# Two blocks of single experts at the end of the line, and the second routed table loaded while they run

### What is the reference?

```python
def run_block(args):
    xblk, e = args
    hid = jax.nn.silu(xblk @ w1[e]) * (xblk @ w3[e])
    return hid @ w2[e]
...
routed = jnp.zeros((T, Dm), F32).at[tok_buf].add(yb.reshape(cap, Dm).astype(F32) * w_buf[:, None])
shared = (jax.nn.silu(t @ ws1) * (t @ ws3)) @ ws2
return (routed + shared.astype(F32)).astype(h.dtype).reshape(B, L, Dm)
...
x = x + gt_f * moe(h, w_router, router_bias, w1, w3, w2, ws1, ws3, ws2)
...
y_prompt = rmsnorm(xp, g_final)
y_sample = rmsnorm(xs, g_final)
```

### What was edited?

The last two groups that hold one expert of four quarters are taken out of the order and put at the end, so that the last two blocks (55 and 56) each hold one expert, and both write into the first table. The last block that writes into the second table is then block 54 (it was 56). SyncE loads the second table and the shared rows of the samples as soon as scatter 54 has landed. VectorE adds the shared rows into the second table's tiles behind its last block, and the tail loads the first table only, each tile on a semaphore of its own. The tables move to other columns of `W`. The line still has 57 blocks and 64 experts, but the other 55 blocks now stand in the order that `even_order` gives for them alone.

```diff
-GROUPS = even_order(groups())
+MADE = groups()
+CLOSING = [x for x in MADE if len(x) == 1 and RANKS[x[0]] == 4][-2:]
+GROUPS = even_order([x for x in MADE if x not in CLOSING]) + CLOSING
...
-ODD_FIRST = min(n // 4 for n, (x, _) in enumerate(QUARTERS) if TABLE_OF[x])
+ODD_UNITS = [n // 4 for n, (x, _) in enumerate(QUARTERS) if TABLE_OF[x]]
+ODD_FIRST, ODD_LAST = min(ODD_UNITS), max(ODD_UNITS)
...
+            sp.wait_ge(y_done, ODD_LAST + 1)
+            sp.wait_ge(scattered[ODD_LAST % 2], 16 * (ODD_LAST // 2 + 1))
+            for i in range(EARLY, TP + EARLY):
+                sp.dma_start(odd_t[i % TP], acc_rows[TABLE + P * (i % TP):TABLE + P * (i % TP) + P, :]).then_inc(odd_in, 16)
+            sp.dma_start(odd_s, in_pieces(acc_rows[TABLE + SEQ:TABLE + TOKENS, :])).then_inc(odd_in, 16)
+            sp.dma_start(sh_s, in_pieces(shared_rows[SEQ:TOKENS, :])).then_inc(odd_in, 16)
...
-            sp.dma_start(acc_s, in_pieces(acc_rows[SEQ:TOKENS, :])).then_inc(sample_in, 16)
-            sp.dma_start(odd_s, in_pieces(acc_rows[TABLE + SEQ:TABLE + TOKENS, :])).then_inc(sample_in, 16)
-            sp.dma_start(sh_s, in_pieces(shared_rows[SEQ:TOKENS, :])).then_inc(sample_in, 16)
             for i in range(TP):
                 sp.dma_start(acc_t[i], acc_rows[P * i:P * i + P, :]).then_inc(acc_in[i], 16)
-                sp.dma_start(odd_t[i], acc_rows[TABLE + P * i:TABLE + P * i + P, :]).then_inc(acc_in[i], 16)
+                if i == 0:
+                    sp.dma_start(acc_s, in_pieces(acc_rows[SEQ:TOKENS, :])).then_inc(sample_in, 16)
...
             dve.wait_ge(x2_in, 16 * (2 + TP - EARLY))
-            dve.wait_ge(sample_in, 16 * 21)
+            dve.wait_ge(odd_in, odd_there)
+            for i in range(EARLY, TP):
+                link(v.tensor_tensor(odd_t[i], odd_t[i], shared_t[i - EARLY], ALU.add))
+            link(v.tensor_tensor(odd_s, odd_s, sh_s, ALU.add))
+            dve.wait_ge(sample_in, 16 * 19)
             link(v.tensor_tensor(acc_s, acc_s, odd_s, ALU.add))
-            link(v.tensor_tensor(acc_s, acc_s, sh_s, ALU.add))
...
             for i in range(TP):
                 dve.wait_ge(acc_in[i], acc_there[i])
-                ins = v.tensor_tensor(acc_t[i], acc_t[i], odd_t[i], ALU.add)
-                if i >= EARLY:
-                    link(ins)
-                    ins = v.tensor_tensor(acc_t[i], acc_t[i], shared_t[i - EARLY], ALU.add)
-                ins.then_inc(x3_ready, 1)
+                v.tensor_tensor(acc_t[i], acc_t[i], odd_t[i], ALU.add).then_inc(x3_ready, 1)
...
-                pool.indirect_dma_start(acc_rows, bass.IndirectOffsetOnAxis(ap=at, axis=0), y_sbs[x % 2], None,
-                                        bounds_check=2 * TABLE - 1, oob_is_err=False,
+                rows = 2 * TABLE if x <= ODD_LAST else TABLE
+                pool.indirect_dma_start(acc_rows[0:rows, :], bass.IndirectOffsetOnAxis(ap=at, axis=0), y_sbs[x % 2], None,
+                                        bounds_check=rows - 1, oob_is_err=False,
                                         compute_op=ALU.add).then_inc(scattered[x % 2], 16)
```

More of the change, by code:

```diff
@@ L96 @@
 USE = tuple(SLOT[:s + 1].count(SLOT[s]) for s in range(NE))
+assert {SLOT[NE - 4], SLOT[NE - 3]} == {1, 2} and max(LAST[NE - 4], LAST[NE - 3]) <= ODD_LAST
 CAPS = tuple(32 * sum(x == s for x, _ in QUARTERS) for s in range(NE))
@@ L178, in build @@
         ring_in = [sem(f"ring_in{r}") for r in range(RING + 1)]
-        acc_in = [win_in[0], win_in[1]] + [win_in[2 + i // 2] for i in range(TP - 2)]
-        acc_there = [16 + 32, 16 + 32] + [16 + 64] * (TP - 2)
+        acc_in = win_in[0:5] + ada_in[0:3]
+        acc_there = [16 + 16] * 5 + [96 + 16] * 3
+        odd_in, odd_there = sh_in[0], 16 * GROUP + 16 * (TP + 2)
         rows_summed = win_in[5]
@@ L241, in build @@
         shared_t = [shw[:, D * i:D * i + D] for i in range(TP - EARLY)]
[L242 to L246, removed]
+        odd_t = [W[:, D * (TP - EARLY + i):D * (TP - EARLY + i) + D] for i in range(TP)]
+        odd_s, sh_s, acc_s = (W[:, D * (2 * TP - EARLY) + SW * x:D * (2 * TP - EARLY) + SW * x + SW] for x in range(3))
+        acc_t = [W[:, 3 * WE + D * i:3 * WE + D * i + D] for i in range(TP)]
         ident = sb("ident", [P, P])
@@ L2070, in _ @@
                         pool.sem_inc(pool_free, 1)
-                        pool.indirect_dma_start(acc_rows, bass.IndirectOffsetOnAxis(ap=slot_cur, axis=0), y_sbs[0], None,
-                                                bounds_check=2 * TABLE - 1, oob_is_err=False,
+                        pool.indirect_dma_start(acc_rows[0:TABLE, :], bass.IndirectOffsetOnAxis(ap=slot_cur, axis=0), y_sbs[0], None,
+                                                bounds_check=TABLE - 1, oob_is_err=False,
                                                 compute_op=ALU.add).then_inc(scattered[0], 16)
```

### Where does the old version spend its time?

One profiled execution on the slowest core, in us unless ns is written; L12 is line 12 of the kernel. 1 busy time (PEld: TensorE's weight loads), 2 busy tenths in 40 slices (PEclk: granted clock), 3 DMA queues, 4 the chain that ended last, 5 costly groups with the idle time before them and its releaser, 6 DMA issues.

```text
span 1492.8 us, 17311 instructions
## 1 busy us (share of the span) xinstructions
PE 1332.8 (89%) x5804; PEld 607.4 (41%) x5804; DVE 851.3 (57%) x2135; ACT 207.2 (14%) x347; POOL 441.3 (30%) x379
## 2 busy tenths in 40 slices
PE   4888999999989999889999988999979999989950
PEld 2444454545454554455543332433323333333410
DVE  1047686989888898997353432443424444333427
ACT  1121213222231313232000000000000000000003
POOL 0000210212111112214345453454434544454410
PEclk8999999999999999999999999999989999998985
DMA  9987311111211101711799998999989999999968
GB/s 331 329 325 284 127 57 45 57 60 43 74 58 45 34 28 45 231 66 57 294 377 377 373 373 322 392 371 375 372 325 372 380 362 364 360 378 347 360 170 328
DMA packets 95099, 360.79 MB, mean 242 GB/s; under 512 B 18253, under 2 KB 32561, under 8 KB 70319
## 3 DMA queue, kind: packets, MB, share of 16 engines
q1 hardware_dynamic: 72903, 304.63, 52.8%
q0 software_dynamic: 20944, 50.89, 13.3%
q10 hardware_dynamic: 1168, 4.23, 0.7%
HBM read 316.07 MB, written 60.10 MB: 252 GB/s over the span
## 4 chain that ended last, share of the span: by engine, by line
PE 46%; DVE 20%; DMA 18%; issue 9%; SPq 4%; ACT 2%; POOL 2%; POOLq 0%; DVEq 0%; ACTq 0%
PE U L1022 16%; PE U L734 9%; PE R L1038 8%; DVE cv L1433 7%; PE R L828 6%; DMA acc_rows<-W,kT 6%; DMA acc_rows<-xr,kT 5%; DMA W<-h_rows,q_r 3%; SPq L443 2%; PE X L781 2%; DMA W<-in_w_ada 2%; PE R L698 1%; DMA front<-h_rows,q_r 1%; PE T L1028 1%; DMA list_tab<-list_val,list_row 1%
## 5 line engine op out<-in xcount | busy, mean ns | idle before, releaser
L734 PE MATMUL U<-W,front 128*128 128x512 f32 x768 | 342.9, 600 | 1.2 <-issue 1.2
L1433 DVE SCALAR_TENSOR_TENSOR cv<-win,cw,cv 128x128 f32<-128x128 f32 x960 | 256.6, 345 | 1.4
L1022 PE MATMUL U<-W,front 128*32 128x512 f32 (+2 forms) x1056 | 204.2, 616 | 24.9 <-issue 24.9
L1022 PE MATMUL U<-W,cat 128*32 128x512 f32 (+2 forms) x848 | 208.8, 616 | 7.7 <-issue 7.7
L734 PEld LDWEIGHTS U<-W,front 128*128 128x128 f32 x768 | 144.9, 194 | 167.6 <-issue 167.6
L1038 PE MATMUL R<-W,glu 128*32 128x512 f32 (+2 forms) x952 | 208.9, 596 | 1.3 <-DVE glu L1752 1.3
L2017 POOL DMA_INDIRECT W<-h_rows,q_r x116 | 117.3, 1011 | 47.9 <-issue 34.8
L1739 DVE STREAM_TRANSPOSE front<-front 128x1024 f32<-128x1024 f32 x28 | 57.2, 2043 | 126.8 <-DMA front<-h_rows,q_r 126.8
L1022 PEld LDWEIGHTS U<-W,front 128*32 128x32 f32 (+2 forms) x1056 | 70.3, 132 | 137.9 <-issue 136.3
L1022 PEld LDWEIGHTS U<-W,cat 128*32 128x32 f32 (+2 forms) x848 | 77.6, 145 | 118.4 <-issue 117.4
L1739 DVE STREAM_TRANSPOSE cat<-W 128x1024 f32<-128x1024 f32 x29 | 59.2, 2040 | 116.1 <-DMA W<-h_rows,q_r 116.1
(11 more groups left out here) (365 smaller groups left out, 1203.6 us busy)
## 6 DMA issues: line engine op xcount, KB each, us to landing
W<-in_w SPq DMA_DIRECT2D x192, 1024.0 KB, 17.6
W<-in_w_ada SPq DMA_DIRECT2D x24, 1024.0 KB, 9.3
W<-in_w_in SPq DMA_DIRECT2D x6, 2048.0 KB, 19.9
W<-acc_rows SPq DMA_DIRECT2D x16, 512.0 KB, 10.5
front<-in_x_prompt SPq DMA_DIRECT2D x8, 512.0 KB
W<-in_w_out SPq DMA_DIRECT2D x1, 4096.0 KB, 17.3
xr<-in_x_prompt SPq DMA_DIRECT2D x8, 512.0 KB, 4.0
acc_rows<-xr SPq DMA_DIRECT2D x8, 512.0 KB, 3.4
```

The source lines that it names most:

```text
L734: last = mm(U[BANK[g]][:, :], hT[:, k, :], w_in[:, k, 512 * g:512 * g + 512], start=k == 0, stop=k == KT - 1)
L1022: last = mm(U[1][cols, :], xgT[z][:, k, cols], w13[:, :, k, :], start=k == 0, stop=k == KT - 1)
L1433: ins = v.scalar_tensor_tensor(cv[:, c, :], win[:, c, w:w + P], cw[:, c, w:w + 1], cv[:, c, :], ALU.mult, ALU.add)
```

### How fast was the old version?

| | before |
|---|---|
| three runs, us | 1491.52, 1496.18, 1497.22 |
| profiled execution, us | 1494.6 |
| its span, us | 1492.8 |
| mean granted TensorE clock | 0.955 |
| PE busy | 1332.8 us (89%) |
| DVE busy | 851.3 us (57%) |
| POOL busy | 441.3 us (30%) |
| HBM traffic | 252 GB/s over the span |

### What was expected?

It took PE and the DMA engines as nearly level in the line, and loads and VectorE as what is left behind the last scatter. Sum: 1496 - 10 (tail) + 13 (added waits) = 1499 us, range 1482 to 1517 us.

### Faster or slower?

The edit cost 1.0% of the run time.

| | before | after |
|---|---|---|
| median of 7 runs, us | 1498.92 (1491.52 to 1500.24) | 1508.57 (1506.54 to 1516.25) |
| ratio, 95% interval | | 1.0102 (1.0079 to 1.0125) |
| span of the profiled execution, us | 1492.8 | 1511.9 |
| PE busy, us | 1332.8 | 1340.3 |

The change made the kernel about 1% slower. Runs of one kernel scatter, beside the first three experiments even in two groups some 7 us apart, so the profiled executions (19.1 us apart), the medians (9.7 us, a quotient of 1.0064) and the ratio (1.0102, some 15 us) give the loss in different sizes. The traces are used for where the time is, the ratios for how much it is, and the size of the loss is known no better than 10 to 15 us.

What follows compares the result with a forecast made beforehand.

Steps and rivals of the forecast that it cites:

- The added waits: In the line of experts: PE waits longer for weights because the other experts are needed sooner, put at 13 us.
- The upper bound of 17 us: In the line: two more experts needed by blocks 49 and 50, 8.5 us each at 371 GB/s, up to 17 us.
- Distance as the mechanism: In the line: expert 59 takes a slot freed by block 48 for block 50; no distance before was under three.
- The rate of the DMA engines: In the line: PE busy 36.92 of 40 us with a DMA share of 1.03 at 371 GB/s, so nearly level.
- The tail without the second table: Behind the last scatter: tiles wait for their own 0.5 MB, then eight adds and norms; about 12 us less.
- The first tile's add: In the tail: it waits only for its tile's own 0.5 MB, estimated at some 5 us.
- The five adds of the shared rows: On VectorE: these adds go ahead of the last scatter, leaving some 21 us of adds and norms to the end.
- What the early load costs: Before the tail: the early 4 MB run beside scatter 55, for which scatter 56 waits; 2 us given back.
- The way to the other side: In the line: the ring hides most of the new order, 3 us added, 1489 us; faster by over 0.5% had chance 0.28.

Runs made afterwards that it cites:

- the first three experiments: New order alone on the kernel before, 1518.15 us; the change with wider slot distances, 1495.74 us; the change with the fifth ring slot used until the last four experts, 1502.76 us.

### Why the prediction came out as it did

The main cause of the measured outcome is the order of the blocks ahead of the two that were put at the end: it gives more experts a slot of the weight ring that is freed too late. With the new order alone, and both tables still loaded behind the last scatter, the kernel was 1.85% slower than before (1.0143 to 1.0227); with the whole change it was 1.02% slower by the ratio and 0.64% by the medians (1498.92 to 1508.57 us). PE's waits for weights grew from 32.6 to 49.7 us, and the line of blocks, from the first block's scaling to the last one's, from 671.5 to 691.5 us, while the tail behind it shrank by 6.2.

The forecast was 1499 us, from a tail 10 us shorter and a line 13 us longer, with 1482 to 1517 as the range. The time was inside it, and the way was right: a gain at the end that the line eats up. But the forecast was a loss of 3 us, and 10 to 15 were measured; that this lies inside is owed to the width of the range. Both terms were off on the hopeful side.

- **The added waits, put at 13 us.** This is the step that was mis-sized most. The line grew by 20.0 us: 17.1 us of waits, and some 3 us in which PE was slower (the granted clock from 800 to 1380 us was 0.96, before 0.97). The upper bound of 17 us had counted two experts more at one place, by the rate of the DMA engines. The waits came along the whole line, most of them in eight blocks at 6 to 11 us, and not as two experts once. Such a bound counts bytes, where the trace shows deadlines. Call the distance of an expert the number of blocks from the one that frees its slot to the one that needs it. The last third of its weights, w2, is issued when the freeing block has ended; it then has no time at distance 2 and one block's time (10.9 us) at distance 3, where the median load took 18.6 us to land.
- **Distance as the mechanism.** That an expert now takes a slot freed two blocks ahead was named, and held: block 50 waited 4.4 us for w2, which was issued at 1380.19, half a microsecond before PE was free for it. But two blocks, not one, had such an expert (21 and 50), and the eleven at distance 3 (before nine) were not counted. Those two blocks took 12.7 us over the usual block, more than half of what the line lost. With another order of the same blocks, with ten at distance 3 and none at 2, the line was 10.0 us shorter and the same change took 1.0016 of the time before (0.9991 to 1.0041). With the one slot of block 50 freed earlier, the wait there was gone. A step that was not named: block 50's first matmuls read w1 and w3, which had landed at 1375.7, before PE was free. They waited for w2 because one semaphore counts all three loads.
- **The rate of the DMA engines.** It was argued that PE and the DMA engines are nearly level, and without that most of the waits are not there. With half of each expert's w2 left unloaded, one sixth of the weights' bytes, the waits fell to 9.7 us in the change and 2.7 in the kernel before, and the change's lag from 1.02% to 0.42%.
- **The tail without the second table, put at -12 us.** Right in size: from the landing of the last scatter to the end it is 30.4 us instead of 41.5. The first tile's add starts 4.8 us after the landing, where 5 were estimated; but the last thing it waited for was the samples' rows and not its own 0.5 MB, so this number was met by luck. The five adds of the shared rows, said to go ahead of the last scatter, ended 1.3 us behind its landing, and VectorE then waited 2.6 us for the samples' rows.
- **What the early load costs, put at 2 us.** It cost 5. The scatter before the last took 11.09 us beside the 4 MB of the second table, 5.83 before, and 6.01 in the kernel with the new order and no early load; the last scatter waits for it. The trace of the kernel before had the price already: beside the loads of weights a scatter took 10.54 us. That scatter is issued by GpSimd and the load by SyncE. The Trainium skill, "DMA: Bandwidth & Descriptors", section "Issuing engines are not separate DMA queues", says that transfers started from the two run on the same 16 DMA engines and interleave; the trace agrees with it, at 11.09 against 6.01 us. So the whole tail gained 6.2 us instead of 10.
- **The way to the other side, 1489 us if the ring hid most of the new order.** It did not happen, and even the order with no expert at distance 2 came only level with the kernel before.

Not settled: the last 10 us by which the line stays longer in the order with wider distances, where two waits stand at distance 4; why of nine blocks at distance 3 only four waited before; and 5 us in the stage ahead of the line, which scatters by 10 us between profiles, but was longer in all four kernels with the early load (770.7 to 775.5 us) than in the three without it (765.3 to 770.1).

### What carries over to other kernels?

Where weights go round a ring, list for every load the step that frees its slot and the step that needs it, and set the time between them against the landing time that the profile shows under that traffic; an order that keeps the mean pace can still break this in single places, and a break can cost a wait. Look too at which load the waiting matmuls read: here the wait at distance 2 was for a load that they do not read, and to wait for it separately is the next thing to try; no run here shows what that gives. When loads are moved ahead of the last serial scatter, count them against the scatter, since they share the DMA engines: here 11 us of tail were bought with 5 us of scatter. And when a reordering is only the means to a change at the end, measure it alone first.

### What did the runs show of the hardware?

With one sixth of the weights' bytes left out of the kernel before, a 1 MB load of w1 or w3 landed in 10.9 us (median) instead of 18.1, and in the order of the change in 12.6 instead of 19.8. The DMA engines' mean busy share from 800 to 1380 us was 0.98 and had been 1.00. So the busy share hid the slack; the GB/s (337 against 365) showed some of it, and the landing time most. The landing time is not one of the load alone: in the same kernel, the change with all its bytes, a 1 MB load landed in 4.8 us when the loads ahead of it had landed, and in 18.6 in the median.
